# Attention: where the softmax denominators are inverted, ScalarE or VectorE

### What does this kernel compute?

```python
def masked_softmax(s, mask):
    s = jnp.where(mask, s, -jnp.inf)
    m = jnp.max(s, axis=-1, keepdims=True)
    e = jnp.exp(s - m)
    den = jnp.sum(e, axis=-1, keepdims=True)
    return e / den, (m + jnp.log(den))[..., 0]
...
    for g in range(N_GROUPS):
        dil = DIL_DILATIONS[g]
        steps = DIL_WINDOWS[g] // dil
        if is_prompt:
            o, lse = dilated_group_prompt(q[:, :, g], k_ctx, v_ctx, dil, steps)
...
    w = jax.nn.softmax(jnp.stack(lses), axis=0)
    o = jnp.einsum('gbth,gbthe->bthe', w, jnp.stack(outs))
```

### What does the change do?

In the attention stage the denominators are inverted by another engine. Before, ACT read the denominator from PSUM, took the natural logarithm into t_nf, and then the exponential of minus that in place. After, DVE reads the denominator from PSUM and writes its reciprocal into t_nf, just ahead of its own multiplication. DVE waits for its previous multiplication before it, since that one reads t_nf. Nothing else is touched.

```diff
--- before.py
+++ after.py
@@ -378,7 +378,7 @@
     a_p = sem("a_p")
     v_mk = sem("v_mk")
     p_vv = sem("p_vv")
-    a_nl = sem("a_nl")
+    v_nl = sem("v_nl")
     v_nm = sem("v_nm")
     p_ckt = sem("p_ckt")
     v_ckt = sem("v_ckt")
@@ -2049,22 +2049,9 @@
                 e.activation(out=t_P[n % 4][:, lo:hi], in_=slot(n, lo, hi), func=AF.Exp, scale=0.125).then_inc(a_p, 1)
             if n % 6 == 5:
                 act_smp(e, n // 6)
-            if n % 3 == 1 and n >= 4:
-                act_att_n(e, (n - 4) // 3)
 
     def heads(st):
         return (slice(0, 64), slice(64, 128)) if st % 2 == 0 else (slice(64, 128), slice(0, 64))
-
-    def act_att_n(e, st):
-
-        num, den = heads(st)
-        nf = t_nf[num]
-        e.wait_ge(p_vv, 3 * st + 3)
-        if st >= 2:
-            e.wait_ge(v_nm, st - 1)
-        e.activation(out=nf, in_=psF[den, 4 + st % 2, :], func=AF.Ln).then_inc(a_nl, 1)
-        e.wait_ge(a_nl, 2 * st + 1)
-        e.activation(out=nf, in_=nf, func=AF.Exp, scale=-1.0).then_inc(a_nl, 1)
 
     def dve_att(e):
         e.wait_ge(v_qs, 48)
@@ -2101,8 +2088,12 @@
 
     def dve_att_n(e, st):
         c, w, hh = att_step(st)
-        e.wait_ge(a_nl, 2 * st + 2)
-        num = heads(st)[0]
+        num, den = heads(st)
+        e.wait_ge(p_vv, 3 * st + 3)
+        if st > 0:
+            e.wait_ge(v_nm, st)
+        e.reciprocal(out=t_nf[num], in_=psF[den, 4 + st % 2, :]).then_inc(v_nl, 1)
+        e.wait_ge(v_nl, st + 1)
         e.tensor_tensor(out=oT[w * 512][num, c, :], in0=psF[num, 4 + st % 2, :], in1=t_nf[num], op=ALU.mult).then_inc(v_nm, 1)
```

### What did one profiled run look like?

How to read it: one execution, slowest core, us unless ns; L and a number is a source line. 1 busy time by engine, 2 the same in 40 slices (tenths; PEclk the granted TensorE clock), 3 DMA queues, 4 the chain that set the end, 5 groups by cost and what they waited for, 6 DMA issues and landing times.

```text
span 3689.8 us, 58866 instructions; the slowest of 8 cores (3663.0 to 3689.8 us)
## 1 busy us (share of the span) xinstructions
PE 3079.8 (83%) x20480; PEld 1589.2 (43%) x20768; DVE 1322.5 (36%) x2539; ACT 1363.3 (37%) x2357; POOL 456.7 (12%) x645
## 2 busy tenths in 40 slices
PE   2898898899839989976789979888788877998995
PEld 1344443344414434432334434434477763443442
DVE  0112312566532123125422132167555546312213
ACT  1212222555553133134432242143266656323213
POOL 0100100111101001000000000045522210000000
PEclk9999999999959999997789999999878879999998
DMA  6864764355737547553434324343467740443432
GB/s 127 158 116 78 120 116 76 46 76 78 120 65 132 100 78 123 110 99 112 137 92 86 69 46 79 65 102 96 96 138 140 146 83 1 75 74 81 90 64 70
DMA packets 212030, 346.90 MB, mean 94 GB/s; under 512 B 67440, under 2 KB 143600, under 8 KB 211488
## 3 DMA queue, kind: packets, MB, share of 16 engines
q0 software_dynamic: 112464, 241.93, 40.2%
q1 hardware_dynamic: 99280, 101.19, 9.2%
HBM read 533.85 MB, written 51.10 MB: 159 GB/s over the span
## 4 chain that ended last, share of the span: by engine, by line
PE 64%; DVE 11%; issue 10%; ACT 9%; DMA 4%; SPq 1%; POOL 1%; DVEq 1%; ACTq 0%; POOLq 0%; another core or an unknown queue 0%
PE psF L806 16%; PE psF L781 15%; PE psF L786 14%; PE psF L2024 3%; PE psF L1814 2%; DVE f_t L590 2%; DVE f_t L592 2%; PE psF L1158 1%; ACT x L602 1%; PE psF L1084 1%; PE psF L2038 1%; DMA k_fm<-k_out 1%; DVE x L544 1%; SPq L643 1%; PE psF L1653 1%
## 5 line engine op out<-in xcount | busy, mean ns | idle before, releaser
L781 PE MATMUL psF<-f_h,f_wup 128*128 128x512 bf16 (+1 forms) x3416 | 695.6, 341 | 103.7 <-ACT f_sa L857 61.8
L786 PE MATMUL psF<-f_h,f_wup 128*128 128x512 bf16 (+1 forms) x3471 | 698.1, 339 | 4.3 <-DVE f_g L904 0.3
L806 PE MATMUL psF<-f_g,f_wdn 128*128 128x512 bf16 (+1 forms) x3487 | 643.6, 337 | 10.2 <-DVE f_g L904 8.5
L904 DVE TENSOR_TENSOR f_g<-psF,f_sa 128x512 bf16<-128x512 f32 (+1 forms) x440 | 253.0, 587 | 1010.1 <-PE psF L786 875.2
L857 ACT ACTIVATE f_sa<-psF 128x512 f32<-128x512 f32 (+1 forms) x440 | 224.3, 510 | 752.2 <-PE psF L781 747.1
L781 PEld LDWEIGHTS psF<-f_h,f_wup 128*128 128x128 bf16 x3520 | 299.0, 98 | 429.9 <-issue 113.3
L786 PEld LDWEIGHTS psF<-f_h,f_wup 128*128 128x128 bf16 x3520 | 301.9, 98 | 343.3 <-issue 14.5
L806 PEld LDWEIGHTS psF<-f_g,f_wdn 128*128 128x128 bf16 x3520 | 295.1, 97 | 345.5 <-issue 10.8
L544 DVE SCALAR_TENSOR_TENSOR x<-psF,mods,x 128x512 f32<-128x512 f32 x192 | 144.0, 750 | 660.6 <-PE psF L806 601.5
L560 ACT ACTIVATE f_z<-x 128x512 bf16<-128x512 f32 (+1 forms) x200 | 108.7, 544 | 615.7 <-DVE x L544 612.0
L728 POOL DMA_DIRECT2D f_wup<-w_up x176 | 93.8, 535 | 1282.6 <-PE psF L786 965.0
(11 more groups left out here) (224 smaller groups left out, 3299.3 us busy)
## 6 DMA issues: line engine op xcount, KB each, us to landing
f_wup<-w_up POOLq DMA_DIRECT2D x176, 512.0 KB, 7.3
f_wdn<-w_dn POOLq DMA_DIRECT2D x64, 704.0 KB, 6.8
ada_w<-w_ada POOLq DMA_DIRECT2D x64, 512.0 KB, 6.6
qscr<-q_st SPq DMA_DIRECT2D x96, 128.0 KB, 1.7
t_v<-vscr SPq DMA_DIRECT2D x16, 768.0 KB, 6.9
t_qz<-qscr SPq DMA_DIRECT2D x64, 192.0 KB, 4.1
g_w<-w_in_v POOLq DMA_DIRECT2D x10, 1024.0 KB, 11.4
g_w<-w_in_r POOLq DMA_DIRECT2D x10, 1024.0 KB, 11.7
```

What stands on the lines that cost most here:

```text
L781: m = e.matmul(pa, lhsT=wt[:, 0, k, :], rhs=f_h[:, k, lo - h0:lo - h0 + n], start=(k == 0), stop=(k == KC - 1))
L786: m = e.matmul(pu, lhsT=wt[:, 1, k, :], rhs=f_h[:, k, lo - h0:lo - h0 + n], start=(k == 0), stop=(k == KC - 1))
L806: m = e.matmul(Y, lhsT=f_wdn[w % 2][:, kk, :], rhs=f_g[:, kk, lo - h0:lo - h0 + n], start=(kk == 0), stop=(kk == NJ - 1))
L904: e.tensor_tensor(out=f_g[:, j, lo - h0:lo - h0 + n], in0=bank(2 + u % 2, n), in1=f_sa[u % 2][:, 0:n], op=ALU.mult).then_inc(v_g, 1)
```

### What were the times without the change?

| what | value |
|---|---|
| median of 3 runs | 3719.07 us (3694.06 to 3901.7) |
| the profiled execution: its time, its span | 3691.53 us, 3689.8 us |
| busy in the span: PE, DVE, ACT, POOL | 83%, 36%, 37%, 12% |
| 64 steps of attention, first to last division | 2668.8 to 3024.7 us |
| granted clock of TensorE, mean of core 0 | 0.928 |

### What did the forecast say?

The prediction took DVE to become the attention stage's bottleneck, though not quite full. At least 75 us of excess work plus 50 to 95 us of waiting was summed to about +125 on 3700: 3825 us, range 3750 to 3915.

### Faster or slower?

The kernel now needs 5.3% more time.

The kernel after takes 3914.72 us (median of 4 runs, 3891.24 to 3995.68) against 3719.41 us before. The ratio is 1.0528, 95% interval 1.0439 to 1.0617: slower.

What follows compares the result with a forecast made beforehand.

Steps and rivals of the forecast that it cites:

- The price of the reciprocal: Attention stage, DVE: a 64x512 reciprocal costs some 6.5 ns an element, about 3.5 us in each step.
- The other reading: Reciprocal on DVE: 44 ns are fixed, it takes 0.75 us, kernel about 3690 us; within 2% got 0.14.
- DVE's work comes to exceed the old pace: Attention stage: DVE's work rises from 3.3 to 6.8 us a step, over 5.65, adding at least 75 us.
- The relief of ACT is worth nothing: Attention stage: two activations leave ACT, 593 and 629 ns, 78 us in all, none long on the path.
- DVE's idle time behind the reciprocal: Attention stage: sample pieces come late, PE then DVE wait; 1.5 to 3 us per two steps, 50 to 95 us.
- The sum: Whole kernel: DVE's excess work and its idle time in the attention stage together add about 125 us.

### Why was the prediction right in direction and wrong in size?

**The main cause.** The reciprocal of a 64x512 float32 block takes DVE 3355 ns, and it stands 64 times in front of short pieces for the sample tokens for which TensorE waits before it may send the next scores. TensorE's scores, ACT's exponential and DVE's mask then stand ahead of the next reciprocal, so these pieces form a closed ring, and almost the full length of the reciprocal goes into each step. A step went from 5.65 to 8.79 us, and the attention stage from 355.9 to 553.8 us, 198 of the 200 us by which the profiled span grew. With a copy of 689 ns in the reciprocal's place the kernel took 3727 us, and the step 6.20 us; with the reciprocal added to the otherwise unchanged kernel before it took 3890 to 3894 us, as slow as the change itself (ratios 1.0518 and 1.0528 to before).

**The price of the reciprocal: right.** It was worked out as some 3.5 us from the only small reciprocal of the trace, 8 elements a partition in 208 ns, where an ordinary operation would need about 164: 44 ns over, on 8 elements. It measured 3.355 us. That all of the 44 ns would grow with the elements was a guess, and it held. At 512 elements it makes a factor of five: a copy of the same block took 689 ns. The other reading, in which the 44 ns are a fixed cost and the reciprocal takes 0.75 us, is refuted. The Trainium skill, page "VectorE: DVE Perf Modes", section "First, the fixed hardware budget", says that a reciprocal runs as an iterated hardware divide with a repeat count of 8. That fits what the trace has, 3355 ns against the 689 of a copy; the count itself no run here shows.

**DVE's work comes to exceed the old pace: right, and a little less than said.** DVE's work was put at 6.8 us a step and is 6.5 (295.34 us busy in 400, at 8.79 us a step). One half of the difference is the reciprocal, 3.36 us in place of 3.5. The other is the old work, put at 3.3 us from a window that reached beyond the stage: in the stage it was 200.37/64 = 3.1 us. The excess over the old pace is (6.5 - 5.65) x 64, about 54 us, where 75 were forecast. But DVE became only the busiest engine, at 74%; its total did not set the pace.

**The relief of ACT is worth nothing: right.** With ACT's logarithm and exponential kept and the reciprocal added beside them, the kernel took 3889.7 and 3893.6 us, no more than the 3891 to 3916 us of the change.

**DVE's idle time behind the reciprocal: this step failed, by its size.** The mechanism was named, DVE's pieces for the sample tokens coming behind a long reciprocal, TensorE waiting, the next scores late. It was put at 1.5 to 3 us for two steps, 50 to 95 us in the stage. DVE idles 8.79 - 6.5 = 2.3 us a step, 4.6 us for two, which makes about 147 us. The forecast treated it as a small addition to a nearly full engine. It is a closed ring, in which DVE, TensorE, ACT and DVE again take turns. The reciprocal is all on the chain (3.4 us of each turn), and every turn passes through a sample piece: in one step the copied keys (TensorE waited 115.4 us for them in all, where it had been 54.0), in the next the summed probabilities (96.2 us, where it had been 4.8). In this ring an instruction's length counted almost in full although the engine had idle time: 2.67 us more of length, from copy to reciprocal, made 2.59 us more of step. A row for it stood there beforehand. TensorE's 54.0 us behind the copied keys said that in every second step it was already held by DVE's order, with a multiplication of 0.69 us and a few other short instructions ahead of the copy. There a reciprocal of some 3.4 us had to be counted in full, about 107 us in 32 steps, and not as the part by which DVE's total exceeds the pace. That the other step would close in the same way (96.2 us) no wait of that size showed beforehand.

Putting the same pieces ahead of the reciprocal, with the same instructions, shows the size of this step: TensorE's two waits fell to 0.0 and 0.2 us, DVE was busy 93%, the pace was 6.82 us and the time 3766 to 3788 us. The order alone is worth 124 of the 198 us. The 74 us that are left are close to the 75 that the forecast had for a full DVE. It is not a clean division into two causes, since the same reordering shortened the kernel before as well, by 60 us in the stage (one execution): measured within one order, the change costs 198 us with the pieces behind it, and 429.7 - 295.8 = 134 us with the pieces ahead.

**The sum.** Measured, it is about 54 + 147 = 201 us, where 125 were forecast. The forecast's own terms, 75 and 50 to 95, make 125 to 170, so the sum took the lowest value of its idle term without a reason. The time came to 3914.72 us, at the upper edge of the range of 3750 to 3915. From the measured 3719.41 us the forecast of 3825 is a move of 106 us, and the move was 195.

**The lower clock fell with the waiting and did not set the pace.** The mean granted clock of TensorE in the stage fell from 0.80 to 0.65, a mixture of the two levels of 2.4 and 1.2 GHz with more of the lower, while TensorE waited more. Its matmuls took 342.35 us in place of 291.91. That did not lengthen the ring: TensorE was held for a sample piece in every one of the 63 steps, 3.3 us in the mean, so longer matmuls ahead of such a wait only shorten it, and the scores that lie on the ring took 1.12 to 1.14 us in the kernel after and 1.10 to 1.14 before. With the sample pieces ahead of the reciprocal the clock was as low, 0.67, and the stage 124 us shorter. No run held the clock fixed.

### What carries over to other kernels?

Before a long instruction is moved to an engine with idle time, follow what stands behind it in that engine's program order, and who waits for that. If this leads round to the instruction itself, count its full length in every turn, whatever the engine's busy share (here 2.59 of 2.67 us, at 74% busy). If not, count at least the excess of the engine's work over the pace. Try short pieces for which another engine waits ahead of the long instruction; it paid in both kernels here, though what is then left behind it is waited for in turn. And where a function has a rare small instance in the trace, compare it with an ordinary operation of the same size: a surplus of 44 ns on 8 elements became 2.67 us on 512.

### What did the runs show of the hardware?

A DVE reciprocal of 64x512 float32 from PSUM took 3355 ns (3350 to 3360 over 64), and a copy of the same block 689 ns: 4.9 times. From the small one (208 ns for 8 elements) to this one it is (3355 - 208)/504 = 6.2 ns an element. ACT's logarithm and exponential of the same block took 593 and 629 ns, so the two together cost a little more than a third of DVE's one instruction.

Not expected was what the reordering does without any reciprocal: the kernel before, with its sample pieces ahead of the step's multiplication, had a pace of 4.70 us in place of 5.65 (one execution), and a granted clock of 0.90 in the stage, against 0.80.
